# Key-weight products with the weights as moving operand and the queries in two halves of the array, each followed by a transposition; the instruction order planned by a table of costs

**Profiler page.** One profiled execution on the slowest core, in us unless ns is written; L12 is line 12 of the kernel. 1 busy time (PEld: TensorE's weight loads), 2 busy tenths in 40 slices (PEclk: granted clock), 3 DMA queues, 4 the chain that ended last, 5 costly groups with the idle time before them and its releaser, 6 DMA issues.

```text
span 707.2 us, 9221 instructions; the slowest of 8 cores (698.1 to 707.2 us)
## 1 busy us (share of the span) xinstructions
PE 628.2 (89%) x3898; PEld 378.2 (53%) x3898; DVE 163.3 (23%) x302; ACT 131.4 (19%) x198; POOL 61.7 (9%) x46
## 2 busy tenths in 40 slices
PE   3478998999999999996999999999999999964764
PEld 1024555666666666663666666666777656511211
DVE  0131302112342323677200005111223210011102
ACT  0221212210112222110321211234113211100000
POOL 1022412110000001000000000023102000000000
PEclk9889998999999999996999999999899999999997
DMA  8999999999977999993799999999999999999993
GB/s 254 333 336 339 343 337 336 338 337 339 329 255 263 297 312 319 311 335 130 243 311 304 326 321 302 314 324 335 342 293 329 340 340 345 336 330 298 328 346 106
DMA packets 31176, 218.46 MB, mean 309 GB/s; under 512 B 3616, under 2 KB 3872, under 8 KB 4896
## 3 DMA queue, kind: packets, MB, share of 16 engines
q1 hardware_dynamic: 31136, 217.88, 92.8%
HBM read 217.34 MB, written 0.52 MB: 308 GB/s over the span
## 4 chain that ended last, share of the span: by engine, by line
PE 68%; DMA 20%; issue 5%; DVE 3%; POOL 1%; SPq 1%; ACT 1%; DVEq 0%; ACTq 0%; POOLq 0%
PE ps L778 27%; DMA raw<-stream 17%; PE ps L801 10%; PE ps L894 5%; PE ps L873 4%; PE ps L829 4%; PE ps L874 3%; PE ps L875 3%; DMA x_rows<-own_rows 3%; PE ps L830 3%; PE ps L831 3%; PE ps L903 1%; PE ps L951 1%; DVE score L1293 1%; DVE top L1291 1%
## 5 line engine op out<-in xcount | busy, mean ns | idle before, releaser
L778 PE MATMUL ps<-raw,own 128*64 128x512 f32 x832 | 219.5, 630 | 31.3 <-DMA raw<-stream 31.2
L801 PEld LDWEIGHTS ps<-q,raw 128*128 128x128 f32 x768 | 91.9, 194 | 17.9 <-issue 12.4
L778 PEld LDWEIGHTS ps<-raw,own 128*64 128x64 f32 x832 | 49.3, 140 | 90.2 <-issue 45.5
L801 PE MATMUL ps<-q,raw 128*128 128x64 f32 x768 | 94.6, 277 | 1.8 <-DMA raw<-stream 1.7
L546 POOL TENSOR_TENSOR xl<-raw,xh 128x224 fp32r<-128x224 f32 x24 | 31.9, 1330 | 486.1 <-ACT xh L606 486.1
L1157 DVE SCALAR_TENSOR_TENSOR tr<-ps,nw,tr 128x512 fp32r<-128x512 f32 (+1 forms) x48 | 31.7, 661 | 127.7 <-ACT tr L654 127.4
L672 ACT ACTIVATE ut<-ps,nw 128x512 f32<-128x512 f32 (+1 forms) x48 | 29.6, 616 | 157.0 <-PE ps L875 157.0
L654 ACT ACTIVATE tr<-ps,nw 128x512 fp32r<-128x512 f32 (+1 forms) x48 | 29.5, 615 | 147.4 <-PE ps L801 147.3
L829 PE MATMUL ps<-xh,tr 128*128 128x256 f32 (+3 forms) x160 | 56.0, 350 | 0.0
L894 PEld LDWEIGHTS ps<-raw,ut 128*64 128x64 f32 x768 | 43.4, 137 | 21.5 <-issue 16.7
L873 PE MATMUL ps<-pt_hi,xh 128*128 128x256 f32 (+3 forms) x160 | 54.6, 341 | 0.0
(11 more groups left out here) (166 smaller groups left out, 453.8 us busy)
## 6 DMA issues: line engine op xcount, KB each, us to landing
raw<-stream SPq DMA_DIRECT2D x204, 1024.0 KB, 10.2
x_rows<-own_rows SPq DMA_DIRECT2D x1, 1024.0 KB, 22.5
ik_raw<-ikw SPq DMA_DIRECT2D x1, 640.0 KB, 24.2
x_t<-own_t SPq DMA_DIRECT2D x1, 512.0 KB, 3.3
x_again<-own_rows SPq DMA_DIRECT2D x2, 256.0 KB, 16.6
post_b<-post_w SPq DMA_DIRECT2D x2, 256.0 KB, 18.4
out<-o_rows SPq DMA_DIRECT2D x4, 128.0 KB, 2.3
cst<-consts SPq DMA_DIRECT2D x1, 66.0 KB, 4.4
```

The costliest lines, as they stand in the source:

```text
L778: ins = mm(ps[T * par:T * par + T, p % 2, :], rows[:, k, :], w[:, GC * par:GC * par + GC], start=k == 0, stop=k == units_of(name) - 1)
L801: ins = mm(dst, w[:, P * n:P * n + P], q, start=first, stop=last)
```

**Timings so far.**

- runs: 710.38, 708.84, 726.16 us; median 710.38 us
- profiled execution: 709.39 us; span of the slowest core 707.2 us
- spans of the 8 cores: 698.1 to 707.2 us
- PE busy, share of the span: 628.2 us, 89%
- DVE, ACT, POOL busy: 163.3, 131.4, 61.7 us
- read from device memory: 217.34 MB in 707.2 us, 308 GB/s

**Computes.**

```python
h = rms_norm(x, pre_norm_w)
z = h @ w_in                      # rq rk rv rg | aq ak av ag | iq ik iw | mq mg | three gates
o_ret = retention(rq, rk, rv)     # 8 heads of 128, decayed causal scores
o_dsa = dsa_attention(aq, ak, av, iq, ik, iw, top_k=128)   # 8 heads; per query the 128 best keys
                                  # of an index score, softmax with ALiBi
y_mem = memory_cross_attention(mq, mem, ...)               # 4 heads of 256, 256 memory tokens
merged = (sigmoid(g_ret) * (silu(rg) * group_norm(o_ret) @ w_up_ret)
          + sigmoid(g_dsa) * (silu(ag) * o_dsa @ w_up_dsa)
          + sigmoid(g_mem) * (silu(mg) * y_mem @ w_up_mem))
out = x + rms_norm(merged @ w_o, post_norm_w)
```

**Change tried.**

- `key` (`absorb_keys`): the weights are now the moving operand and the queries the stationary one, head by head into the lower and upper 64 rows of KEYS, in the form of `value_products`. ACT copies the bank to a new tile `kz` of two buffers (`keys_out_of`), PE turns it by 4 transpositions (2 for M) into the bank that was TURN (`turn_keys`, item `T`), and `keys_hi` and `keys_lo` read that.
- `turn` goes to bank MISC and is one of its items in order; its `post` stands right behind it.
- `make_schedule`: items of a key step stand in one order (unit, `keys out`, `T` of the step before, `S` of the one before that, then other work), and projection units follow by `catch_up`: a running sum of PE time by a table `COST` is held against a running sum of landing times, and units are dealt while the first leads by more than `backlog`. `even_schedule` tries values of `backlog`. All six other `xT` units come in the first six key steps.
- The index keys are four separate sums that DVE adds; `spare` multiplies in float32r; the selection does two instructions a unit, and is begun at key step 21 where it was begun at 26.

```diff
-FILLS = {("key", R): 64, ("key", A): 48, ("val", R): 32, ("val", A): 32, ("key", M): 16, ("val", M): 16}
+COST = {"T": 0.6, "S": 2.1, "U": 2.1, "turn": 0.5, ...
+PROJECTION_COST, LANDING = 0.88, 1.57
+    def catch_up(least, reserve):
+        n = 0
+        while todo > reserve and (n < least or pe - landed[-1] > backlog) and n < 8:
+            if not fill(1):
+                return
+            n += 1
+    def key_step(s, first):
+        unit("key", s // 16, s % 16)
+        emit("keys out", s)
+        if s > first:
+            emit("T", s - 1)
+            emit("tsplit", s - 1)
+        if s > first + 1:
+            emit("S", s - 2)
+def even_schedule():
+    for n in range(80):
+        schedule, left = make_schedule(0.25 * n)
+        if left > KEPT_BACK:
+            return make_schedule(0.25 * max(n - 1, 0))[0]
+    return schedule
...
+            def keys_out_of(s):
+                act.wait_ge(used, used_by("key", s // 16, s % 16))
+                act.wait_ge(own_ready, 1)
+                at_least(act, keys_turned, s - 1)
+                n = columns(s // 16)
+                nc.scalar.activation(kz[:, s % 2, 0:n], ps[:, KEYS, 0:n], ACT.Copy).then_inc(keys_out, 1)
...
-                at_least(pe, t_lo, s)
-                for n in range(8):
...
-                        dst = ps[:, KEYS, :].rearrange("p (j h t) -> p h j t", j=BLOCKS, h=8)[:, h]
-                        q = q_of[m][:, n, :].rearrange("p (j t) -> p j t", j=BLOCKS)
-                    ins = mm(dst, w[:, P * n:P * n + P], q, start=first, stop=last)
+                at_least(pe, keys_out, s)
+                for n in ((0, 2, 1, 3, 4, 6, 5, 7) if m == M else range(8)):
+                    h = n // 2 if m == M else n
+                    rows, at = slice(T * (h % 2), T * (h % 2) + T), P * (h // 2)
+                    ins = mm(ps[rows, KEYS, at:at + P], q_of[m][:, n, :], w[:, P * n:P * n + P],
...
+            def turn_keys(s):
+                m = s // 16
+                pe.wait_ge(keys_out, s + 1)
+                at_least(pe, t_lo, s)
+                for i in range(columns(m) // P):
...
+                        dst = ps[:, TURNED_KEYS, :].rearrange("p (j i r t) -> p i r j t", j=BLOCKS, i=4, r=2)[:, i]
+                    ins = nc.tensor.transpose(dst, kz[:, s % 2, P * i:P * i + P], ident)
+                ins.then_inc(keys_turned, 1)
...
             def turn(j):
+                misc_bank(("turn", j))
                 pe.wait_ge(z_ready, j + 1)
-                at_least(pe, turn_free, j)
...
-                    ins = nc.tensor.transpose(ps[:, TURN, P * i:P * i + P], zs[:, P * i:P * i + P], ident)
+                    ins = nc.tensor.transpose(ps[:, MISC, P * i:P * i + P], zs[:, P * i:P * i + P], ident)
...
                     if next(pieces, True):
                         next(selection, None)
+                        next(selection, None)
```

More of the change, by code:

```diff
@@ L145, in fill @@
+    todo = sum(units_of(name) for name, _ in fillers)
+    filler = None
     def fill(n):
+        nonlocal filler, todo
         for _ in range(n):
[L147 to L158, removed]
@@ L170, in make_schedule @@
             unit("xT", k // 13)
-    fill(POST_AFTER)
+    fill(TURN_AFTER + 1)
     for s in range(32):
[L173 to L229, removed]
+        key_step(s, 0)
+        if s < 6:
+            unit("xT", s + 2)
+        if s == 3:
+            emit("iw")
+        elif s == 5:
+            emit("iw2")
+        elif s == 7:
+            emit("decay")
+        elif s == 8:
+            emit("sums", 1)
+            after(2, "spread", 1)
+        elif 9 <= s < 13:
+            emit("ik", s - 9)
+        elif 13 <= s < 21:
+            emit("idx", s - 13)
+        elif s == 21:
+            emit("score")
+        elif s == 28:
+            emit("spares", 0)
+        elif s > 28:
+            emit("spare", s - 29)
@@ new lines, in make_schedule @@
+        if s == 14:
+            emit("weighted decay")
+        elif s == 17:
+            after(1, "softmax", R)
+            for r in range(3):
+                after(4 + 2 * r, "PT", R, r)
+        elif s >= 20 and s % 2 == 0:
+            unit("xr", s // 2 - 10)
+        catch_up(1, reserve)
+    last_key_steps(31)
+    after(1, "softmax", A)
+    after(3, "exps", A)
+    after(5, "weigh", A)
+    for r in range(3):
+        after(8 + 2 * r, "PT", A, r)
+    unit("xr", 6)
+    catch_up(1, reserve)
@@ L230, in make_schedule @@
     for s in range(32):
-        m, b = divmod(s, 16)
+        value_step(s, 0)
         if s == 0:
             unit("xr", 7)
[L234 to L242, removed]
+        elif s == 16:
             turn_later("or", 0)
-        if m == A and b in (9, 11, 13, 15):
-            unit("mT", (b - 9) // 2)
@@ L246, in make_schedule @@
-        prior = (m, b)
-    unit("val", *prior)
+        elif s in (25, 27, 29, 31):
+            unit("mT", (s - 25) // 2)
+        catch_up(1, reserve)
+    unit("val", A, 15)
     turn_later("od", 0)
     for s in range(32, 48):
[L252 to L265, removed]
@@ L266, in make_schedule @@
-    emit("S", 47)
+        key_step(s, 32)
+        if s == 35:
+            emit("sums", 0)
+            after(2, "spread", 0)
+        elif s in (38, 40, 42, 44):
+            unit("mr", (s - 38) // 2)
+        catch_up(1, reserve)
+    last_key_steps(47)
     after(1, "softmax", M)
@@ L629, in tanh @@
                     return
[L630 removed]
+                act.wait_ge(misc_full, turned_at(j))
                 if job[0] in th:
```

197 lines of the change are left out of this document (122 added, 75 removed).

**Effect.** The edit saved 5.2% of the run time.

The changed kernel took 674.81 us (median of 4 runs, 671.73 to 674.99), the kernel before beside it 711.27 us (median of 4): a ratio of 0.948, 95% interval 0.946 to 0.951. Some executions of every kernel fall into a slower state; the ratios and their intervals leave these out, the medians do not. The forecast was 680 us with a range of 666 to 700; the rival "all of it is covered" had 672. The time lies between these two.

What follows compares the result with a forecast made beforehand. The prediction took the weight stream and PE to limit the kernel by turns. A floor of 671 us plus 8 us of idle stream gave 679 for the profiled execution, and 1 more for the median made 680 us, range 666 to 700.

Steps and rivals of the forecast that it cites:

- all of it is covered: Rival: the ring covers every wait and the stream never stops, 672 us, down to 666; chance 0.22.
- Two limits that take turns, and 40 us to win from the stream: From 50 to 640 us weight stream and PE alternate as limit; a full stream would take 40.5 us less, floor 669.
- `key` at 0.92: A `key` unit on PE in its new form takes 0.92 us like `val`, instead of 1.82.
- `T` at 0.59, scattering free: The four new transpositions on PE take 0.59 us like `turn`; writing runs of 16 columns costs nothing visible.
- a dear `T`: Rival: scattered writes slow `T` on PE's path in R and A; 717 us at three times `turn`; chance 0.06.
- halves that do not overlap: Rival: `key` on PE stays at 1.82 us, 27 us more, 707 us; chance 0.05.
- PE's sum from key unit 2 of R to `U` 31: PE's items in R and A add up to 407.5 us against the stream's 398.3, so PE falls 9 us behind.
- the 8 us in which the stream was to stop: By the end of A's values PE is 22 us behind; the ring covers 13.9, so the stream idles 8 us.
- half clocks: PE runs at half clock after the waits at `spread` and the selection's third, 2.65 us each, 5.3 together.
- The waits: PE waits for DVE: 3 us at `spread`, and 1.9 and 2.6 during the selection, together 4.5.
- the rival of more waits: Rival: bank MISC's 50 items up to `um` and half clocks add another 10 to 25 us, 690 to 705; chance 0.15.
- The ring's cover of 13.9 us: The 12-unit ring holds 18.7 us, less 4.8 from issue to landing, so PE can lag 13.9 us before the stream idles.

Runs made afterwards that it cites:

- half a megabyte less: Changed kernel with `spread` four units later and its own tokens' norm rows loaded once, 0.5 MB instead of 1 MB: 680.49 us, ratio 0.952 to the kernel before.
- doubled turns: Changed kernel with each turn of a key product of R and A done twice: 688.19 us (0.961); again, beside the changed kernel's 675.54 us, 682.96 us (0.962).
- late spread: Changed kernel with `spread` six units behind the sums instead of two: 684.19 us, ratio 0.956, beside the changed kernel's 683.21 us.
- tripled turns: Changed kernel with each turn of a key product of R and A done three times: 700.09 us, ratio 0.977 to the kernel before.

**Why the prediction held, and where it missed.**

- **Two limits that take turns, and 40 us to win from the stream:** right. The stream moved 11.3 MB more in the same 590 us, 33.5 of the 40.5 us. On three chips the changed kernel took 674.8 and 675.5 us where its stream moved 338 GB/s from 186 to 318 us, and 683.2 where it moved 335, which fits, as does the gain with half a megabyte less.
- **`key` at 0.92:** 0.98. **`T` at 0.59, scattering free:** 0.41, and free (0.10 a transposition scattered or not). The rivals of a dear `T` and of halves that do not overlap are out. (For a time of 725 us a `T` of 2.04 would be needed by the prediction's own sum, 680 + 31 x 1.45, not the 1.85 that it names.)
- **The step that failed is PE's sum from key unit 2 of R to `U` 31,** a term that was sized too large, and through it the 8 us in which the stream was to stop. Taken from start to start, without the idle time between them, these items make 400.1 us in the trace, half clocks included. The sum had 407.5, and 5.3 more for the half clocks. 181 projection units took 0.913 us in the mean instead of 0.96 (8.5 us less), 31 `T` 0.43 instead of 0.59 (5.0 less); 30 `key` took 3.0 more, and the `U` are 32, not 31 (2.4 more); the rest, the 22 us that were estimated among it, is within 1 us. The 0.94 and 1.01 of the earlier trace rows came from a list in which each projection unit or two stood between other shapes. In the new list they stand in rows (four in 3.48 us, 177.71 to 181.19 above, 0.87 each). That the change groups its items by shape, the prediction priced at nothing. In the version that is not grouped a projection unit takes 0.946, a `key` 0.92 and a `T` 0.58, near the prediction's prices, and the same items take 404.0 us.
- **The waits:** 3.85 at `spread` (3 taken), 2.0 at one `T` (4.5 at two), 0.8 behind `var` (none taken): 6.7 us for 7.5, and the rival of more waits is out. Two half clocks behind them 2.7 us (5.3 taken), and one of 2.7 at 60 us that was not foreseen, behind 2.0 us of waiting for data (granted clock 0.57 from 58 to 66 us); all of it is in the 400.1. So PE comes to 400.1 + 6.7 = 406.8 us where the prediction had 407.5 + 12.8 = 420.3, and trails the stream's 398.3 by 8.5 us, not by 22. The stretch took 409.6 us (60.05 to 469.69): PE waits for data in it for 2.7 us only. Both limits are nearly met there.
- **The ring's cover of 13.9 us** is not exact. By it the lag of 8.5 us costs nothing; but from 50 to 500 us the stream moved 149.9 MB, which at 337 GB/s take 444.7 us, so 5.3 us were lost without a stop. With the doubled turns PE lags by 418.2 - 398.3 = 19.9 us, and the cover leaves 6.0; 7.4 were measured. So two misses partly cancel: with PE's sum as it was, the prediction's own rule has no stop and 672 us, and the loss that the rule does not know brought the time back towards 680. That 680 is only 5 us off is in part luck.
- **The sum.** From 500 us on the two windows moved 46.7 MB in 140 us, 1.5 us lost at 337 GB/s (the prediction allowed 2). 669 + 5.3 + 1.5 = 676 us for the profiled execution, which took 675.0 where the prediction had 679.
- **Where the loss lay, and what stays open:** the prediction had the only loss between the selection and the end of A's values. The 328 GB/s from 50 to 186 us, ahead of the selection, are 136 x 9 / 337 = 3.6 us of these 5.3. The eight cores moved 328 to 336 there, in the kernel before 335 to 338. The profiled core is the slowest; core 0, with 336, ended 9 us earlier (663.8 us). Why the cores part here is open. The late spread did not bring the rate back (328 there too, though on another chip).

**What to carry to other kernels.**

When two engines take turns as the limit, add up both sums along the new list and price the items as their new neighbours leave them, not as the old list shows them. Where a ring feeds the engine, do not count on all of its cover: watch GB/s and how many transfers are under way, since a share of 0.99 can hide 8% of lost rate. A part that takes work off one limit and a part that levels the two can each be worth the same; here either one undone cost some 11 us.

**What the runs showed of the hardware.**

- The same matmuls take longer between items of another shape: a key step 7.78 instead of 7.42 us, a `T` 0.59 instead of 0.41, a projection unit 0.96 to 1.01 instead of 0.87. `key` takes 0.87 in front of a projection unit and 0.97 in front of `T`, so over the whole list part of this cancels.
- From 186 to 318 us the stream moved 311 to 338 GB/s at a DMA share of 0.99 to 1.00; in stretches of 5 us of the tripled turns 302 with 2.5 to 3 pairs under way and 333 with 4.5 to 5.
- The chips differ more for the changed kernel (674.81 to 683.21 us, 1.2%) than for the kernel before (711.27 and 715.06 beside them, 0.5%).
- In one execution the cores' streams differ: 328 to 336 GB/s from 50 to 186 us in the changed kernel, with spans from 663.8 to 672.8 us.
